# Branch products of a two-layer mixer block, from fp32 to three fp32r parts

### Which function is being tuned?

```python
def merge(outs, gate_pre):
    gates = jax.nn.sigmoid(gate_pre).reshape(gate_pre.shape[:-1] + (N_BRANCH, D_MODEL))
    acc = gates[..., 0, :] * (outs[0] @ w_branch[0])          # outs[n]: T x 256, w_branch[n]: 256 x 1024
    for n in range(1, N_BRANCH):
        acc = acc + gates[..., n, :] * (outs[n] @ w_branch[n])
    return acc @ w_out
```

### Which lines change?

The branch products are computed in three fp32r parts, as the other large products are. `OUT` with its two buffers is gone; the branch output is first written in place as a whole (`raw`), ScalarE copies it to `OUT_HI`, VectorE writes the rest to `OUT_LO`, and there is one such buffer for all branches, so that its copy waits for the last branch product of the merge before. The high parts of branch weights have one buffer `whb` of 128x512 values, filled ahead of each pair of tiles (m = 2j, 2j+1) after the last branch product that reads it; the low parts go beside the low parts of the gate weights.

```diff
+        whb = sb("whb", 2 * 256, F32R)[:, :]
...
+        OUT_HI, OUT_LO = [part(i, 2).rearrange("p (j t) -> p j t", j=2) for i in (8, 10)]
...
+        def branch_weights(raw):
+            return raw[:, KD * 256:SLOT]
...
 # TensorE, merge
-                    slot = weights(pe, ("gate", l, n, j))
-                    wb = slot[:, 2048:2560].rearrange("p (k c) -> p k c", k=2)
+                    wb_hi, wb_lo = [w.rearrange("p (k c) -> p k c", k=2)
+                                    for w in (whb, branch_weights(low_of(l, ("gate", n, j))))]
                     parted(("gt", l, n, m), l, ("gate", n, j), i, M_HI, M_LO, nt)
                     if m == 0:
                         pe.wait_ge(*s_og.at(("og", n, l, last_round if n == ML else 1)))
-                    dense(("br", l, n, m), wb, i * P, OUT[:, n % 2], 2, nt)
+                    if i == 0:
+                        pe.wait_ge(*s_bl.at(("bl", l, n, j)))
+                    ps = bank(("br", l, n, m))
+                    c = slice(i * P, i * P + P)
+                    for k in range(2):
+                        pe.matmul(ps[:, 0:nt], wb_hi[:, k, c], OUT_HI[:, k, 0:nt], start=(k == 0), stop=False)
+                        pe.matmul(ps[:, 0:nt], wb_hi[:, k, c], OUT_LO[:, k, 0:nt], start=False, stop=False)
+                        last = pe.matmul(ps[:, 0:nt], wb_lo[:, k, c], OUT_HI[:, k, 0:nt], start=False, stop=(k == 1))
+                    last.then_inc(*product.up(("br", l, n, m)))
...
 # ScalarE
+            def branch_high(l, n, j):
+                i = MERGES.index((l, n, 2 * j))
+                raw = weights(act, ("gate", l, n, j))
+                if i:
+                    act.wait_ge(*product.at(("br", *MERGES[i - 1])))
+                act.activation(whb, branch_weights(raw), ACT.Copy).then_inc(*s_bh.up(("bh", l, n, j)))
+
+            def gated_high(l, n, j, raw, a):
+                i = MERGES.index((l, n, 0))
+                if i:
+                    act.wait_ge(*product.at(("br", *MERGES[i - 1])))
+                act.wait_ge(*s_raw.at(("raw", n, l, j)))
...
+                act.activation(o, r, ACT.Copy).then_inc(*s_oh.up(("oh", n, l, j)))
...
             def merge(l, n, ms=range(KD)):
...
                     if m % 2 == 0:
+                        branch_high(l, n, m // 2)
                         part_high(l, next_part(("gate", n, m // 2)))
...
 # VectorE
+            def gated_low(l, n, raw):
+                nt = T if l == 0 else LAT
+                for j in range(2):
+                    dve.wait_ge(*s_oh.at(("oh", n, l, j)))
+                    dve.scalar_tensor_tensor(out=OUT_LO[:, j, 0:nt], in0=raw[:, j, 0:nt], scalar=1.0, in1=OUT_HI[:, j, 0:nt],
+                                             op0=ALU.mult, op1=ALU.subtract)\
+                        .then_inc(*s_og.up(("og", n, l, j)))
+
+            def branch_low(l, n, j):
+                a = (place[("gate", l, n, j)] % SLOTS) * SLOT
+                dve.wait_ge(*s_bh.at(("bh", l, n, j)))
+                dve.tensor_tensor(branch_weights(low_of(l, ("gate", n, j))), branch_weights(ring[:, a:a + SLOT]), whb,
+                                  ALU.subtract).then_inc(*s_bl.up(("bl", l, n, j)))
...
             def merge(l, n, ms=range(KD)):
...
                     if m % 2 == 0:
+                        branch_low(l, n, m // 2)
                         part_low(l, next_part(("gate", n, m // 2)))
```

More of the change, by code:

```diff
@@ L244, in build @@
         with ExitStack() as shared:
-            H, OUT, ACC, arena, X, ring = [shared.enter_context(nc.sbuf_tensor(name, [P, units * T], F32))
-                                  for name, units in (("H", KD), ("OUT", 4), ("ACC", KD), ("arena", 45), ("X", KD),
+            H, _, ACC, arena, X, ring = [shared.enter_context(nc.sbuf_tensor(name, [P, units * T], F32))
+                                  for name, units in (("H", KD), ("split", 4), ("ACC", KD), ("arena", 45), ("X", KD),
                                                       ("ring", SLOTS * SLOT // T))]
@@ L251, in build @@
         ACC = ACC[:, :].rearrange("p (k t) -> p k t", k=KD)
-        OUT = OUT[:, :].rearrange("p (n j t) -> p n j t", n=2, j=2)
         PS = [ctx.enter_context(nc.psum_tensor(f"ps{b}", [P, T], F32)) for b in range(ROTATING + 2)]
@@ L394, in build @@
         s_og = signal("branch_gated")
+        s_raw = signal("branch_gated_whole")
+        s_oh = signal("branch_gated_high")
+        s_bh = signal("branch_weights_high")
+        s_bl = signal("branch_weights_low")
         s_la = signal("mlstm_scalar")
@@ L1476, in branch_tokens @@
                         .then_inc(*s_oa.up(("ort", ML, l, g)))
+            def branch_high(l, n, j):
[9 more added lines that the diff above has]
+                act.wait_ge(*s_raw.at(("raw", n, l, j)))
+                if n == ML:
+                    o, r = OUT_HI[:, :, a], raw[:, :, a]
+                else:
+                    o, r = OUT_HI[:, j, a], raw[:, j, a]
+                act.activation(o, r, ACT.Copy).then_inc(*s_oh.up(("oh", n, l, j)))
             def merge(l, n, ms=range(KD)):
@@ L1685, in _ @@
                 branch_features(HG, l)
+                evac(l, "rg", 0)
                 for j in range(2):
-                    evac(l, "rg", j)
+                    gated_high(l, HG, j, HGT, slice(0, nt))
+                evac(l, "rg", 1)
                 swap_halves(l)
@@ L1695, in _ @@
                 part_high(l, ("gate", ML, 0))
+                for g in range(2 if l == 0 else 1):
+                    gated_high(l, ML, g, LO, slice(g * LAT, (g + 1) * LAT))
                 mla_latents(l)
@@ L1701, in _ @@
                 mla_exp(l, *work[0], 0)
+                for j in range(2):
+                    gated_high(l, RT, j, RG, slice(0, nt))
                 for n, (h, g) in enumerate(work):
@@ L1710, in _ @@
                     act.activation(RS[:, j, 0:nt], ps[:, 0:nt], ACT.Copy).then_inc(*s_oa.up(("rb", l, j)))
+                for j in range(2):
+                    gated_high(l, MLA, j, RS, slice(0, nt))
                 merge(l, MLA)
@@ L1989, in branch_features @@
                         .then_inc(*s_ov.up(("on", n, l, j)))
+                for j in range(2):
+                    dve.wait_ge(*s_ov.at(("on", n, l, j)))
+                    dve.wait_ge(*s_pa.at((name, l, j if n == HG else 1)))
+                    dve.tensor_tensor(gate[:, j, 0:nt], RS[:, j, 0:nt], gate[:, j, 0:nt], ALU.mult)\
+                        .then_inc(*s_raw.up(("raw", n, l, j)))
                 if n == HG:
                     part_low(l, ("gate", n, 0))
[L1992 to L1996, removed]
+                gated_low(l, n, gate)
             def branch_tokens(l):
@@ L2019, in branch_tokens @@
                     ps = read(dve, ("ot", ML, l, g))
-                    freed(("ot", ML, l, g), "branch_gated", ("og", ML, l, g))
+                    freed(("ot", ML, l, g), "branch_gated_whole", ("raw", ML, l, g))
                     for j in range(2):
-                        last = dve.scalar_tensor_tensor(out=OUT[:, ML % 2, j, a], in0=ps[:, j * 256:(j + 1) * 256],
+                        last = dve.scalar_tensor_tensor(out=LO[:, j, a], in0=ps[:, j * 256:(j + 1) * 256],
                                                         scalar=prm(l, "mln"), in1=LO[:, j, a], op0=ALU.mult, op1=ALU.mult)
-                    last.then_inc(*s_og.up(("og", ML, l, g)))
+                    last.then_inc(*s_raw.up(("raw", ML, l, g)))
+                for g in rounds:
+                    a = slice(g * LAT, (g + 1) * LAT)
+                    dve.wait_ge(*s_oh.at(("oh", ML, l, g)))
+                    dve.scalar_tensor_tensor(out=OUT_LO[:, :, a], in0=LO[:, :, a], scalar=1.0, in1=OUT_HI[:, :, a],
+                                             op0=ALU.mult, op1=ALU.subtract)\
+                        .then_inc(*s_og.up(("og", ML, l, g)))
             def merge(l, n, ms=range(KD)):
@@ L2371, in _ @@
                     dve.wait_ge(*s_oa.at(("rb", l, j)))
-                    freed(("o", MLA, l, j), "branch_gated", ("og", MLA, l, j))
-                    dve.tensor_tensor(OUT[:, MLA % 2, j, 0:nt], PS[ROTATING + j][:, 0:nt], RS[:, j, 0:nt], ALU.mult)\
-                        .then_inc(*s_og.up(("og", MLA, l, j)))
+                    freed(("o", MLA, l, j), "branch_gated_whole", ("raw", MLA, l, j))
+                    dve.tensor_tensor(RS[:, j, 0:nt], PS[ROTATING + j][:, 0:nt], RS[:, j, 0:nt], ALU.mult)\
+                        .then_inc(*s_raw.up(("raw", MLA, l, j)))
+                gated_low(l, MLA, RS)
                 merge(l, MLA)
```

### Where does the old version spend its time?

One profiled execution on the slowest core, in us unless ns is written; L12 is line 12 of the kernel. 1 busy time (PEld: TensorE's weight loads), 2 busy tenths in 40 slices (PEclk: granted clock), 3 DMA queues, 4 the chain that ended last, 5 costly groups with the idle time before them and its releaser, 6 DMA issues.

```text
span 1652.6 us, 24818 instructions
## 1 busy us (share of the span) xinstructions
PE 1578.5 (96%) x10540; PEld 1276.6 (77%) x10540; DVE 782.8 (47%) x1225; ACT 637.5 (39%) x959; POOL 201.6 (12%) x172
## 2 busy tenths in 40 slices
PE   5999999999999999899999999999999899989998
PEld 3888776765567777677777777688888668989998
DVE  4386236643633235532323223558367574565553
ACT  5623233253443234332113322452344554455452
POOL 0000002223001120121002200000004201112130
PEclk8999999999999999999999999899999999999999
DMA  8221323222031243254443535232242323445552
GB/s 354 104 103 53 134 90 115 80 72 95 33 115 58 90 160 122 92 200 172 151 180 138 193 131 198 80 128 80 84 144 71 133 92 128 160 161 197 179 181 100
DMA packets 36446, 212.83 MB, mean 129 GB/s; under 512 B 3888, under 2 KB 7344, under 8 KB 12656
## 3 DMA queue, kind: packets, MB, share of 16 engines
q1 hardware_dynamic: 36336, 211.24, 35.6%
HBM read 209.13 MB, written 2.10 MB: 128 GB/s over the span
## 4 chain that ended last, share of the span: by engine, by line
PE 88%; DVE 5%; ACT 3%; DMA 2%; issue 1%; SPq 0%; DVEq 0%; ACTq 0%
PE ps L1075 10%; PE ps L1076 10%; PE ps L1077 10%; PE ps L531 10%; PE ps L533 9%; PE ps L532 9%; PE ps L509 5%; PE ps L586 3%; PE ps L712 2%; PE ps L905 2%; PE ps L542 1%; PE ps L543 1%; PE ps L544 1%; PE ps L1020 1%; PE ps L642 1%
## 5 line engine op out<-in xcount | busy, mean ns | idle before, releaser
L531 PE MATMUL ps<-parts,whi 128*128 128x512 f32 (+1 forms) x928 | 332.1, 358 | 8.9 <-issue 4.7
L533 PE MATMUL ps<-parts 128*128 128x512 f32 (+1 forms) x960 | 330.2, 344 | 0.0
L1077 PE MATMUL ps<-parts 128*128 128x512 f32 (+1 forms) x960 | 323.0, 337 | 0.0
L532 PE MATMUL ps<-parts,whi 128*128 128x512 f32 (+1 forms) x928 | 319.0, 344 | 0.0
L1075 PE MATMUL ps<-parts 128*128 128x512 f32 (+1 forms) x928 | 315.3, 340 | 0.0
L1076 PE MATMUL ps<-parts 128*128 128x512 f32 (+1 forms) x928 | 312.5, 337 | 0.0
L1823 DVE TENSOR_TENSOR parts<-ring,parts 128x1024 fp32r<-128x1024 f32 x124 | 147.6, 1232 | 251.6 <-ACT parts L1378 251.6
L1378 ACT ACTIVATE parts<-ring 128x1024 fp32r<-128x1024 f32 x124 | 124.4, 1050 | 266.5 <-PE ps L1077 254.6
L1797 DVE TENSOR_TENSOR parts<-ring,whi 128x1024 fp32r<-128x1024 f32 (+1 forms) x136 | 162.3, 1235 | 112.5 <-ACT whi L1337 112.4
L531 PEld LDWEIGHTS ps<-parts,whi 128*128 128x128 f32 x928 | 175.9, 190 | 46.0 <-issue 24.3
L533 PEld LDWEIGHTS ps<-parts 128*128 128x128 f32 x960 | 181.6, 189 | 23.0
(11 more groups left out here) (269 smaller groups left out, 2000.5 us busy)
## 6 DMA issues: line engine op xcount, KB each, us to landing
ring<-in_w_ff SPq DMA_DIRECT2D x64, 1024.0 KB, 4.8
ring<-in_w_in SPq DMA_DIRECT2D x60, 1024.0 KB, 4.9
ring<-in_w_mod SPq DMA_DIRECT2D x40, 1024.0 KB, 4.8
arena<-in_w_mod SPq DMA_DIRECT2D x8, 1024.0 KB, 20.4
ring<-in_w_branch SPq DMA_DIRECT2D x32, 256.0 KB, 5.3
ring<-in_w_out SPq DMA_DIRECT2D x8, 1024.0 KB, 5.1
arena<-in_tables_rt SPq DMA_DIRECT2D x2, 1280.0 KB, 7.6
X<-in_x SPq DMA_DIRECT2D x2, 1024.0 KB, 6.6
```

The lines of the kernel that those rows point to most:

```text
L531: pe.matmul(ps[0:m, 0:n], w_hi[:, k, c], x_hi[:, k, 0:n], start=(k == 0), stop=False)
L532: pe.matmul(ps[0:m, 0:n], w_hi[:, k, c], x_lo[:, k, 0:n], start=False, stop=False)
L533: last = pe.matmul(ps[0:m, 0:n], w_lo[:, k, c], x_hi[:, k, 0:n], start=False, stop=(k == KD - 1))
L1077: last = pe.matmul(ps[:, 0:nt], w_lo[:, k, c], x_hi[:, k, 0:nt], start=False, stop=(k == kt - 1))
```

### How fast was the old version?

| what | before |
|---|---|
| time, median of 3 runs | 1659.28 us (1655.78 to 1662.82) |
| profiled execution: time / span | 1654.53 us / 1652.6 us |
| busy share: TensorE matmul / weight load / VectorE / ScalarE / GpSimd | 96% / 77% / 47% / 39% / 12% |
| chain of work that ended last: TensorE / VectorE / ScalarE / DMA | 88% / 5% / 3% / 2% |
| fp32 branch products (line L509 with `OUT`): records, busy | 256, 93.0 us |
| high parts of weights on ScalarE, 128x1024 (L1337) | 1043 ns each |
| low parts of weights on VectorE, 128x1024 (L1797) | 1235 ns each |
| product of gate and branch on VectorE (L2035) | 553 ns each, both sizes |

### Faster or slower?

The kernel now needs 2.4% more time.

The changed kernel takes 1696.7 us (median, 1695.46 to 1698.11) against 1657.53 us, the median of four executions of the kernel before: a ratio of 1.0237, 95% interval 1.0212 to 1.0262, so it is 39 us slower. The two profiled executions differ by 41.6 us in span.

A forecast was written before the change was run, and what follows sets the result against it. TensorE was taken to bound the kernel. Products gain 16 to 18 us, added waits cost 11 to 13 us, a few of them absorbed: a gain of about 6 us, 1653 us, range 1641 to 1664 us.

The forecast's parts named there:

- The gain of the products: Branch products as six fp32r matmuls: 0.35 us a tile saved in layer 0, 0.14 in layer 1, 16 to 18 us in all.
- That TensorE bounds the kernel: TensorE is busy for 96% of the span and holds 88% of the chain, so its savings and waits reach the end.
- The waits at mLSTM's tile 4: TensorE waits at this tile's branch product for the weight split: some 3 us in layer 0, 4.5 us in layer 1.
- The retention pairs of layer 1: Smaller waits of TensorE in layer 1's retention merge, 3 to 4 us in all.
- The waits in HGRN2's merges: Smaller waits of TensorE for the weight split in HGRN2, 1 to 2 us.
- That later waits would absorb a few us: Of the 11 to 13 us of added waits, later waits of TensorE take up a few us.
- The way to end slower: Waits delay ScalarE's and VectorE's softmax and rotary chains; layer-1 retention pairs lose 3 us each: about 1668 us; slower, chance 0.10.

### Why was the prediction wrong?

The main cause: TensorE waits 26.0 us, at 13 branch products, for the split of the branch weights, which ScalarE and VectorE reach late in their fixed orders, and its clock falls behind the waits. With the split moved one pair of tiles ahead, into two buffers in turn, and the products and all added work left, the kernel took 1657.1 us in place of 1696.7, the time of the kernel before (ratio 1.0004, 0.9985 to 1.0023). With fp32 products kept and only a stand-in for the split, TensorE's wait for it made 37 us (1700.9 against 1663.8).

**The gain of the products** was forecast as 0.35 us a tile in layer 0 and 0.14 in layer 1, 16 to 18 us in all. It held: 0.38 and 0.14 us in the undisturbed MLA merges, about 17 us. That TensorE bounds the kernel held too, which is why its waits count in full.

**The waits at mLSTM's tile 4** were forecast as 3 and 4.5 us and measured 3.39 and 5.13. The retention pairs of layer 1, forecast as 3 to 4 us, gave 2.7. Two waits that had no term, at retention's first pair in layer 0 and mLSTM's last in layer 1, gave 2.1.

**The waits in HGRN2's merges** are the term that was mis-sized: 1 to 2 us were forecast and 12.7 measured, six waits of 0.35 to 3.71 us in both layers. The prediction followed ScalarE's order, to see when the high part would be there, and added 0.7 us for VectorE's subtraction. At HGRN2's tile 2 the high part was there at 257.89 us, but the subtraction stands in VectorE's program behind the mLSTM scores, which wait for GpSimd, and began at 261.58. The Trainium skill, "TensorE: Matmul & The Clock Gate", section "Architectural detail: the array is 16× 32×32, not 1× 128×128", says that ScalarE and VectorE take their instructions strictly in the order given; the trace agrees with those 3.7 us, in which the subtraction had all its inputs.

**TensorE's clock** had no term in the sum. It fell from 0.984 to 0.968 of full speed, so the time that it withheld went from 26 to 54 us. Behind the wait at HGRN2's tile 2, 16 matmuls took 1.94 us that take 1.07 at full clock: TensorE ran at 1.2 in place of 2.4 GHz. The same page of the Trainium skill, section "What's actually happening", states that TensorE's clock has these two levels; the trace agrees, with granted clocks of 0.50 and 1.00. Most of the added 28 us goes with the waits for the weights: with their split a pair ahead the clock withheld 33 us ((1 - 0.980) x 1652.2), so some 21 went and 7 stayed. The longest piece at half speed, 13.7 us in layer 0, is among those that stayed: no wait stands right before it, in the changed kernel or with the split a pair ahead.

**That later waits would absorb a few us** held: TensorE's idle time grew by 28.7 us, 3 less than the 31.9 of the new waits. It was far too little beside the two terms above.

**The split of the branch outputs** was not given a price. It stands ahead of other work in the orders of ScalarE and VectorE, and in two places TensorE waits 5.9 us more for the work behind it (6.9 against 4.0 us, 5.3 against 2.3).

**The way to end slower** that was named, retention pairs of layer 1 that lose 3 us each, is not the one that happened; it was HGRN2's merges between the mLSTM pieces.

The sum from the two traces: -17 us for the products, +28.7 for the idle time, up to +28 for the clock is 40 us; the spans differ by 41.6.

Without the waits for the weights, the products' 17 us still did not show. The split of the weights was not the reason: as mere added work, with fp32 products and no wait for it, the kernel took 1657.6 us against 1656.7. With the HGRN2 merges put back to fp32 and the other three left in parts the kernel took 1650.2 against 1658.3 us, ratio 0.9953 (0.9937 to 0.9969). So much of the gain is given back in and around the HGRN2 merges: between the first and seventh tile of layer 0 the clock was 0.90 with their products in parts, 1.00 with them in fp32, and TensorE waits longer behind their split output (6.5 us where 2.3 stood before the change). Whether the clock falls there because the branch product is shorter, or because the narrow mLSTM matmuls behind it come at another moment, stays open: in the kernel with fp32 products in which TensorE waited for a stand-in of the split, such a fall, 10.2 us long, came in these matmuls too, 7 us behind a wait of 0.58 us. Each form was profiled once.

### What carries over to other kernels?

When TensorE is to wait for something that another engine now has to make, look for it in that engine's own order, on every engine of the chain: a copy of 0.6 us and a subtraction of 0.7 us made waits up to 5.1 us, because each stood behind other work, part of which waited for another engine. Make such operands a step ahead, with a second buffer, as the weights of the gates already were. Price a wait of TensorE above its length: here 25.0 us of waits cost 37.

### What did the runs show of the hardware?

With the split of the branch weights a pair ahead, the clock fell to half for 13.7 us with TensorE busy throughout and no idle time in the 18 us in front, in narrow matmuls (128x65) behind a branch product in fp32r parts; 40 of them took 6.99 us. The same 40 behind an fp32 product, in the kernel with HGRN2's products in fp32, took 4.68 us. Other rows of 40 behind products in parts took 4.68 us as well, and one behind fp32 products took 6.42, so what brings the fall on is not settled.

A move of operands by 64 bytes, the mixer input's low part and the weights ring, went with another pace of fp32r matmuls. TensorE's timeline with the split a pair ahead and the move, where the step is 0.227 us in the kernel before:

```profile
577.62 0.40 PE L544 MATMUL ps<-parts,whi 128*128 128x512 f32 x1
577.85 0.40 PE L545 MATMUL ps<-parts 128*128 128x512 f32 x1
578.09 0.39 PE L543 MATMUL ps<-parts,whi 128*128 128x512 f32 x1
578.32 0.39 PE L544 MATMUL ps<-parts,whi 128*128 128x512 f32 x1
```

Steps are 0.23 to 0.24 us. With fp32 products and added work, seven MLA tiles of layer 0 took 55.72 us with the move and 55.17 without, those of layer 1 25.83 against 26.18: slower at 512 columns, faster at 256. The kernels with the move took 1663.8 and 1660.6 us, those without 1657.6 and 1657.1.
